# A two-block transformer layer on one core: the ends of the post-norms by halves, and small work re-ordered

## The chip, the cores and the metric

The kernel runs on one core of a Trainium2 chip (trn2). The metric is the device time of one execution in microseconds (us). TensorE (PE) multiplies, VectorE (DVE), ScalarE (ACT) and GpSimd (POOL) work on tiles in SBUF and PSUM, and SyncE (SP) and ScalarE issue DMAs; each engine runs its own stream of instructions, and semaphores order them against each other.

## The reference

Two layers follow each other on x of 1024 tokens by 1024 features. What matters here, first of the first layer, then of the second:

```python
mix = jnp.concatenate([y_rwkv, o.reshape(B, S, DIFF_DIM)], axis=-1).astype(h.dtype)
h = h + rms_norm(mix @ w_out[l], ln_attn_post[l])          # post-norm 0
hn = rms_norm(h, ln_ffn_pre[l])
u = causal_dwconv(hn @ w_up[l], conv_w[l], conv_b[l])
gate, val = jnp.split(u, 2, axis=-1)
f = (jax.nn.gelu(gate, approximate=True) * val) @ w_down[l]
h = h + rms_norm(f, ln_ffn_post[l])                         # post-norm 1
...
h = rms_norm_2(x, norm1[l])
proj = h @ w_in[l]
qa, ka, va, fa, qc, kc, vc, gates = jnp.split(proj, SPLITS, axis=-1)
log_f = jax.nn.log_sigmoid((fa + forget_bias[l]).astype(jnp.float32))
o_a = forgetting_attention(qa, ka, va, log_f)    # scores plus cumsum of log_f, causal softmax
o_b = chunk_band_attention(qc, kc, vc, rel_bias) # a band of keys, with a bias by distance
```

rms_norm(x, g) is x / sqrt(mean(x * x) + 1e-6) * g. So each post-norm needs the mean square of all eight feature tiles before its first tile can be scaled, and the pre-norm behind it needs another one.

## The kernel before

Activations stand with features on the 128 partitions, in KT = 8 tiles of 128 by 1024 tokens. A product is made as three in fp32r: high parts of weights and inputs, and each one's low part with the other's high part. A *unit* is one output tile of 128 features: 8 input tiles x 3 products x 2 halves of 512 tokens = 48 matmuls (`unit_products`). Units are numbered through the program (`U_OUT`, `U_UP`, `U_FA`, `U_QKV2`, ...), and unit n uses weight buffer and PSUM bank pair n % 2. For each unit SyncE loads the weights (`load_w`), ScalarE makes their high part (`split_hi`), GpSimd the low part (`split_lo`); in the second layer's attention VectorE does the latter (`gate_lo`). "Up unit k" below is unit U_UP + k; the "units of the second block" are U_QKV2 + u.

A post-norm runs thus. While TensorE makes the eight tiles of the product (units U_OUT to U_OUT + 7 in the first, `down_products` with its partial sums added into y by `add_one` in the second), ScalarE squares each finished tile into sq (`square_act`) and VectorE adds the squares into ss (`square_sum_dve`). `post_sums_pe` sums ss and the last tile's squares over partitions on TensorE, `stat_root_act` takes the root on ScalarE, `stat_reciprocal` inverts it on VectorE and `spread_pe` spreads it over the partitions on TensorE. Then `post_norm` takes tile after tile: scale (`post_scale`), add to the residual (`post_add`), ScalarE's high part and square (`post_norm_act` through `prep_act`), VectorE's low part (`prep_dve`), while TensorE makes the sums of these squares and the products of the next two units as the tiles come (`paced_units`). The residual's tiles are loaded by SyncE, each released by an addition, and stored again by ScalarE's queue.

Behind the first post-norm GpSimd zeroes y for the down-projection's partial sums and goes on with the low parts of up unit 2 and on. In a chunk of the up-projection VectorE takes each unit out of PSUM times the row factors rstd (L2498), adds two taps of the convolution (L2508) and multiplies gate and value (L2519); ScalarE makes the first tap, the gelu and the high part, and the down-projection's weights are split (`split_down_hi`, `split_down_lo`) before those of up unit 4.

Behind the second post-norm comes a unit of forget gates (U_FA), whose logarithm and running sum take VectorE and ScalarE in turn, and then 24 units that VectorE takes out into stage (L3221, L3224). SyncE's queue holds, in order of u, the weights of unit u and other stores, among them at u = 2 that of rel_d, 32 copies of eight rows.

The attention takes 8 pairs of heads (b), each with 8 query blocks (n). On VectorE a step is, in the order of the code: the reciprocal of the sums, the scaling of both heads' probabilities (`sc`, L2204), the maxima of two steps ahead (L2148), a finished gate unit taken out (`gate_evac`, L2168), the low part of weights (`gate_lo`, L2186), the low part of an output (`low`, L2179) in steps 0 and 5, and copies of TensorE's transposes for the second head (`turned_copy`, L2132). TensorE fills the step with matmuls of 16 gate units (L1954), all into one bank pair, so a unit's first matmul waits until the unit before it is taken out.

## Time and profile before

| | us |
|---|---|
| median of 3 runs (lowest, highest) | 3165.24 (3164.25, 3165.67) |
| the profiled execution: its time | 3167.0 |
| its span, first to last instruction | 3165.3 |
| TensorE busy in it | 3027.9 (96%) |
| VectorE, ScalarE, GpSimd busy | 1525.4, 968.9, 634.3 |

The profile is of one execution. A busy time counts an engine's instructions; what an engine waits for is read from the bracket at a line's end, which gives the idle time before the instruction and what ended it.

### The profile page before, as it was taken

The page shows a single profiled execution, that of the slowest core. Times are in us where ns is not written, and L with a number is a line of the kernel's source. Part 1 is how long each engine was busy: PE and PEld are TensorE (multiplying, and loading weights), DVE is VectorE, ACT ScalarE, POOL GpSimd, SP SyncE. Part 2 cuts the span into 40 slices and gives each one's busy share as a digit, 9 for nine tenths or more (in the row PEclk, how much of TensorE's full clock was granted, in tenths as well). Part 3 has the DMA queues.
Part 4 walks back from the last instruction along what each step waited for, and adds up shares of the span by engine and source line. Part 5 has one row for each costly group of instructions (what it writes and reads, how often), then busy time and mean ns, then how long its engine had stood idle before and what let it go on. Part 6 is the DMA issues. An engine that isn't in the chain of part 4 may idle for free.

```text
span 3165.3 us, 48821 instructions
## 1 busy us (share of the span) xinstructions
PE 3027.9 (96%) x20514; PEld 2431.4 (77%) x20514; DVE 1525.4 (48%) x1859; ACT 968.9 (31%) x1438; POOL 634.3 (20%) x276
## 2 busy tenths in 40 slices
PE   8999988888999999999899999999899999999999
PEld 6877867777788888888678867666688888888887
DVE  3166677722644444445711145555553444444445
ACT  3155555623422222222411143334332211111112
POOL 4311122312321222122143300000022222122211
PEclk9999999999999999999899999999999999999999
DMA  6533410022411111111454533444544310111111
GB/s 206 164 99 108 146 70 25 25 76 62 151 47 40 60 46 46 46 40 40 128 168 129 170 113 116 129 143 128 199 138 137 116 49 31 53 53 53 46 33 67
DMA packets 235008, 292.80 MB, mean 93 GB/s; under 512 B 10057, under 2 KB 182226, under 8 KB 234842
## 3 DMA queue, kind: packets, MB, share of 16 engines
q1 hardware_dynamic: 219866, 243.22, 25.1%
q10 hardware_dynamic: 14976, 47.19, 3.9%
q8 instruction: 126, 2.06, 0.3%
q14 instruction: 40, 0.33, 0.0%
HBM read 209.86 MB, written 80.51 MB: 92 GB/s over the span
## 4 chain that ended last, share of the span: by engine, by line
PE 84%; DVE 6%; issue 5%; ACT 2%; DMA 2%; POOL 1%; SPq 0%; DVEq 0%; ACTq 0%; POOLq 0%
PE ps L369 62%; PE ps L1954 4%; PE ps L541 4%; PE ps L1385 4%; PE ps L2005 2%; PE ps L2024 2%; PE ps L1982 1%; PE ps L1448 1%; PE ps L1985 1%; DMA wraw<-in_w_in 1%; DMA residual<-src 1%; DVE cb L2567 1%; DVE y L2463 1%; DVE stage L2168 0%; PE ps L1426 0%
## 5 line engine op out<-in xcount | busy, mean ns | idle before, releaser
L346 POOL TENSOR_TENSOR wl<-wraw,wh 128x1024 fp32r<-128x1024 f32 x151 | 369.1, 2445 | 1672.0 <-ACT wh L341 1672.0
L369 PE MATMUL ps<-xh,wh 128*128 128x512 f32 x2192 | 683.5, 393 | 12.1 <-POOL wl L346 5.2
L369 PE MATMUL ps<-xl,wh 128*128 128x512 f32 x2192 | 678.1, 391 | 0.0
L369 PE MATMUL ps<-xh,wl 128*128 128x512 f32 x2192 | 677.7, 390 | 0.0
L369 PEld LDWEIGHTS ps<-xh,wh 128*128 128x128 f32 x2192 | 410.1, 189 | 110.9 <-issue 12.0
L369 PEld LDWEIGHTS ps<-xl,wh 128*128 128x128 f32 x2192 | 413.4, 189 | 86.8
L369 PEld LDWEIGHTS ps<-xh,wl 128*128 128x128 f32 x2192 | 413.1, 188 | 86.9
L341 ACT ACTIVATE wh<-wraw 128x1024 fp32r<-128x1024 f32 x167 | 177.0, 1060 | 928.2 <-PE ps L369 860.5
L2463 DVE TENSOR_TENSOR y<-ps,y 128x1024 f32<-128x1024 f32 x208 | 253.3, 1222 | 240.3 <-PE ps L369 240.1
L2366 POOL TENSOR_TENSOR dl<-draw,dh 128x2048 fp32r<-128x2048 f32 x25 | 119.1, 4765 | 521.2 <-ACT dh L2362 521.2
L2508 DVE SCALAR_TENSOR_TENSOR cb<-ub,cols,cb 128x1024 f32<-128x1024 f32 x88 | 130.6, 1484 | 61.1 <-ACT cb L2545 56.0
L369 PE MATMUL ps<-dh,fh 128*128 128x512 f32 x480 | 149.4, 392 | 6.0 <-DVE y L2463 6.0
L369 PE MATMUL ps<-dl,fh 128*128 128x512 f32 x480 | 148.0, 389 | 0.0
L369 PE MATMUL ps<-dh,fl 128*128 128x512 f32 x480 | 147.9, 389 | 0.0
L2498 DVE TENSOR_TENSOR ub<-ps,rstd 128x1024 f32<-128x1024 f32 x44 | 53.9, 1225 | 171.9 <-PE ps L369 171.7
L2567 DVE TENSOR_TENSOR cb<-ps,rstd 128x1024 f32<-128x1024 f32 x32 | 39.2, 1225 | 198.0 <-PE ps L369 194.1
L2148 DVE CUSTOM_DVE_ANT_0 pbuf<-ps,bias 128x640 f32<-128x640 f32 (+7 forms) x128 | 85.5, 705 | 97.5 <-PE ps L1990 49.6
L2362 ACT ACTIVATE dh<-draw 128x2048 fp32r<-128x2048 f32 x25 | 47.8, 1913 | 235.3 <-PE ps L369 235.3
L2005 PE MATMUL ps<-ident,pbuf 128*128 128x128 f32 x528 | 93.8, 286 | 20.2 <-DVE pbuf L2204 9.6
L369 PEld LDWEIGHTS ps<-dh,fh 128*128 128x128 f32 x480 | 89.0, 188 | 29.4 <-DVE y L2463 11.5
L2005 PEld LDWEIGHTS ps<-ident,pbuf 128*128 128x128 f32 x528 | 60.9, 143 | 59.3 <-DVE pbuf L2204 17.1
L369 PEld LDWEIGHTS ps<-dl,fh 128*128 128x128 f32 x480 | 90.1, 188 | 19.0
(345 smaller groups left out, 4402.2 us busy)
## 6 DMA issues: line engine op xcount, KB each, us to landing
wraw<-in_w_up SPq DMA_DIRECT2D x76, 512.0 KB, 3.9
wraw<-in_w_in SPq DMA_DIRECT2D x67, 512.0 KB, 4.2
draw<-in_w_down SPq DMA_DIRECT2D x27, 1024.0 KB, 5.0
residual<-src ACTq DMA_DIRECT2D x32, 512.0 KB, 5.0
proj<-stage SPq DMA_DIRECT2D x30, 512.0 KB, 3.0
qk_hi<-hs ACTq DMA_DIRECT2D x24, 512.0 KB, 2.8
qk_lo<-ls SPq DMA_DIRECT2D x24, 512.0 KB, 2.9
kh<-qk_hi SPq DMA_DIRECT2D x48, 256.0 KB, 6.9
```

The source lines that it names most:

```text
L341: nc.scalar.activation(wh[:, s, :, :], wraw[:, s, :, :], ACT.Copy).then_inc(w_hi, 1)
L346: nc.gpsimd.tensor_tensor(wl[:, s, :, :], wraw[:, s, :, :], wh[:, s, :, :].bitcast(F32), ALU.subtract).then_inc(w_lo, 1)
L369: mm = nc.tensor.matmul(ps[:, bank + h, :], w, x[:, h * HALF:(h + 1) * HALF], start=start and k == 0, stop=stop and k == 2)
L541: return nc.tensor.matmul(to, left, right, **kw)
L1385: ins = mm(ps[:, 2 * fill_slot(u) + h, :], w[:, s, kt, :], x[:, kt, h * HALF:(h + 1) * HALF], start=kt == 0 and part == 0, stop=kt == KT - ...
L1954: ins = mm(ps[:, 6 + h, :], w[:, s, kt, :], x[:, kt, h * HALF:(h + 1) * HALF], start=kt == 0 and part == 0, stop=kt == KT - 1 and part == 2)
L2005: ins = nc.tensor.transpose(ps[:, bank, (k - 4 * g) * P:(k - 4 * g + 1) * P], pbuf[:, (TT * b + n) % 3, m, k * P:(k + 1) * P], ident[:, :])
L2148: a2_dve.done(nc.vector.tensor_tensor_reduce(pbuf[:, step % 3, m, 0:size], ps[:, 2 * m:2 * m + 2, :].rearrange("p a n -> p (a n)")[:, 0:size],
L2366: nc.gpsimd.tensor_tensor(dl[:, :, :], draw[:, :, :], dh[:, :, :].bitcast(F32), ALU.subtract)\
L2463: nc.vector.tensor_tensor(y[:, m, :], bank2(2 + m % 2), y[:, m, :], ALU.add).then_inc(down_added, 1)
L2508: ff1_dve.done(nc.vector.scalar_tensor_tensor(out=cb[:, r, :], in0=ub[:, r, 2 - back:T + 2 - back], scalar=col_at("conv_w", (2 - back) * 2 ...
L2567: nc.vector.tensor_tensor(cb[:, 0, :], bank2((U_UP2 + t) % 2), rstd[:, :], ALU.mult)\
```

## The change

- The last unit of the output projection and the last tile of the last down-projection are made half after half (`half_products`). In the first post-norm ScalarE squares the halves from PSUM and copies the tile to y only behind the root. In the second VectorE adds the halves separately, ScalarE squares them separately, VectorE sums only six tiles and TensorE sums the squares of the last two itself. A root of a constant at the start of that stage loads ScalarE's table.
- In both post-norms VectorE makes the high part of the last tile, and ScalarE only squares it.
- GpSimd zeroes y after the low part of up unit 3 and not before that of unit 2.
- Unit 0 of the second block is taken out before the logarithm is ready (`evict2` holds the loop's old body). The store of rel_d goes from u = 2 to u = 9 to 12, in four parts.
- In the attention a gate unit that ends in a step's second part is taken out in the next step, behind the first scaling; the low part of weights comes behind the step's copies, and the output's low part of step 5 behind the first of them.

```diff
+        def half_products(pe, bank, tiles):
+
+            for h in range(2):
+                for i, (w_hi_, w_lo_, x_hi_, x_lo_) in enumerate(tiles):
+                    for w, x, k in ((w_hi_, x_hi_, 0), (w_hi_, x_lo_, 1), (w_lo_, x_hi_, 2)):
+                        mm = nc.tensor.matmul(ps[:, bank + h, :], w, x[:, h * HALF:(h + 1) * HALF],
+                                              start=i == 0 and k == 0, stop=i == len(tiles) - 1 and k == 2)
+                if h == 0:
+                    mm.then_inc(half_done, 1)
+            return mm
...
+        def square_halves(act, q, half, waits):
+
+            act.wait_ge(ss_done, q - 1)
+            for h, (done, count) in enumerate(waits):
+                act.wait_ge(done, count)
+                ins = nc.scalar.activation(sq[:, q % 2, h * HALF:(h + 1) * HALF], half(h), ACT.Square)
+            ins.then_inc(x_sq, 1)
...
-        def post_sums_pe(pe, q):
+        def post_sums_pe(pe, q, summed=KT - 1):
 
             pe.wait_ge(stat_root, q // KT)
-            pe.wait_ge(ss_done, q + KT - 1)
+            pe.wait_ge(ss_done, q + summed)
             quarter_sums(ss, True, False)
+            if summed < KT - 1:
+                pe.wait_ge(x_sq, q + KT - 1)
+                quarter_sums(sq[:, 0, :], False, False).then_inc(ss_done, 1)
             pe.wait_ge(x_sq, q + KT)
             quarter_sums(sq[:, 1, :], False, True).then_inc(ss_done, 1)
...
+        def evict2(dve, u):
+            n, k = U_QKV2 + u, u % 2
+            dve.wait_ge(mm_done, n + 1)
+            stage_free(dve, u)
...
+                        if m == 0:
+                            for u in evicts:
+                                gate_evac(u)
+                            evicts = []
...
+                    if n == 0 and b:
+                        low(b - 1, 1)
+                    for g in groups_of(b, n):
+                        turned_copy(dve, a2_dve, b, n, 1, g)
+                        if n == 5 and g == groups_of(b, n)[0]:
+                            low(b, 0)
+                    evicts += UNIT_ENDS.get((b, n, 1), ())
+                    if n == TT - 1:
+                        for u in evicts:
+                            gate_evac(u)
+                        evicts = []
+                        if b + 1 < PAIRS:
+                            begin(b + 1)
                     for u in lows:
                         gate_lo(u)
-                    lows = []
-                    if n == 0 and b:
-                        low(b - 1, 1)
-                    if n == 5:
-                        low(b, 0)
-                    for g in groups_of(b, n):
-                        turned_copy(dve, a2_dve, b, n, 1, g)
-                    for u in UNIT_ENDS.get((b, n, 1), ()):
-                        gate_evac(u)
-                    lows += [u for part in range(2) for u in UNIT_ENDS.get((b, n, part), ())]
-                    if n == TT - 1 and b + 1 < PAIRS:
-                        begin(b + 1)
+                    lows = [u for part in range(2) for u in UNIT_ENDS.get((b, n, part), ())]
...
                 if kt + 1 < KT:
+                    if k == 0 and kt + 1 == KT - 1:
+                        dve.wait_ge(evac_done, U_OUT + KT)
                     post_scale(dve, kt + 1)
+                else:
+                    dve.wait_ge(added, KT * (k + 1))
+                    dve.wait_ge(x_hi, r0 + kt)
+                    nc.vector.tensor_scalar(xh[:, kt, :], src[:, kt % 2, :], col(pre_gain, kt), None, ALU.mult)\
+                        .then_inc(x_hi, 1)
                 prep_dve(dve, r0 + kt, q0 + kt, pre_gain)
...
+                if kt < KT - 1:
+                    prep_act(act, r0 + kt, q0 + kt, pre_gain, (added, KT * k + kt + 1))
+                else:
+                    act.wait_ge(added, KT * (k + 1))
+                    square_act(act, q0 + kt, src[:, kt % 2, :])
...
+                if behind and m == KT - 1:
+                    mm = half_products(pe, 4 + 2 * (m % 2),
+                                       [(hi[:, kt, m * P:(m + 1) * P], lo[:, kt, m * P:(m + 1) * P],
+                                         fh[:, par, kt, :], fl[:, par, kt, :]) for kt in range(2)])
+                for kt in range(0 if behind and m == KT - 1 else 2):
...
-            for m in range(KT):
+            for m in range(KT if squares is None else KT - 1):
                 add_one(dve, d, m)
-                if squares is not None:
-                    if m:
-                        square_sum_dve(dve, squares + m - 1)
+                if squares is not None and m:
+                    square_sum_dve(dve, squares + m - 1)
+            if squares is not None:
+                for h, (done, count) in enumerate(((half_done, 2), (down_done, KT * (d + 1) + 1))):
+                    part = slice(h * HALF, (h + 1) * HALF)
+                    dve.wait_ge(done, count)
+                    nc.vector.tensor_tensor(y[:, KT - 1, part], ps[:, 6 + h, :], y[:, KT - 1, part], ALU.add)\
+                        .then_inc((half_added, down_added)[h], 1)
...
+            nc.scalar.activation(small[:, 6:7], small[:, 0:1], ACT.Sqrt, bias=small[:, 0:1], scale=1.0 / D)\
+                .then_inc(root_table, 1)
+            for m in range(KT - 1):
                 act.wait_ge(down_added, KT * d + m + 2)
                 square_act(act, q0 + m, y[:, m, :])
+            square_halves(act, q0 + KT - 1, lambda h: y[:, KT - 1, h * HALF:(h + 1) * HALF],
+                          ((half_added, 1), (down_added, KT * (d + 1) + 1)))
...
+                if 9 <= u < 9 + REL_STORES:
+                    copies = REL_COPIES // REL_STORES
                     sp.wait_ge(rel_filled, 1)
-                    sp.dma_start(rel_d, rel[:, :].rearrange("h (o n) -> h o n", o=1)
-                                 .to_broadcast([FOX_HEADS, REL_COPIES, REL_ROW])).then_inc(rel_stored, 16)
+                    sp.dma_start(rel_d[:, (u - 9) * copies:(u - 8) * copies, :],
+                                 rel[:, :].rearrange("h (o n) -> h o n", o=1)
+                                 .to_broadcast([FOX_HEADS, copies, REL_ROW])).then_inc(rel_stored, 16)
...
+            for k in range(2, 6):
+                if k == 4:
+                    for kt in range(KT):
+                        nc.gpsimd.memset(y[:, kt, :], 0.0).then_inc(y_zero, 1)
+                    split_down_lo(pool, 0)
+                split_lo(pool, U_UP + k, k % 2)
+            with pool.Fori(1, DOWN1 - 1) as c:
...
+                if kt < KT - 1:
+                    act.wait_ge(mm_done, n + 1)
+                    nc.scalar.activation(y[:, kt, :], bank2(n % 2), ACT.Copy).then_inc(evac_done, 1)
+                    act.wait_ge(evac_done, n + 1)
+                    square_act(act, 8 + kt, y[:, kt, :])
+                else:
+                    square_halves(act, 8 + kt, lambda h: ps[:, 2 * (n % 2) + h, :], ((half_done, 1), (mm_done, n + 1)))
+            stat_root_act(act, 1)
+            nc.scalar.activation(y[:, KT - 1, :], bank2((U_UP - 1) % 2), ACT.Copy).then_inc(evac_done, 1)
             split_hi(act, U_UP + 1, 1)
-            stat_root_act(act, 1)
...
+            n, s = U_UP - 1, (U_UP - 1) % 2
+            pe.wait_ge(w_lo, n + 1)
+            pe.wait_ge(evac_done, n - 1)
+            half_products(pe, 2 * s, [(wh[:, s, kt, :], wl[:, s, kt, :], xh[:, kt, :], xl[:, kt, :])
+                                      for kt in range(KT)]).then_inc(mm_done, 1)
             post_sums_pe(pe, 8)
...
-            post_sums_pe(pe, 24)
+            post_sums_pe(pe, 24, KT - 2)
...
             nc.vector.tensor_scalar(cneg[:, :], fa[:, :], 0.0, None, ALU.min).then_inc(fa_dve, 1)
+            evict2(dve, 0)
```

## Rows read from the trace of the kernel before

**Rows 1.** The page: busy time of each engine in the span.
```profile
PE 3027.9 (96%) x20514; PEld 2431.4 (77%) x20514; DVE 1525.4 (48%) x1859; ACT 968.9 (31%) x1438; POOL 634.3 (20%) x276
```
**Rows 2.** Timeline, first post-norm: start, duration, engine, line, operation, count [idle before <- releaser].
```profile
776.32 1.02 ACT L2926 ACTIVATE y<-ps 128x1024 f32<-128x1024 f32 x1 [7.75 <-PE ps L369]
...
778.49 0.64 PE L387 MATMUL ps<-sq,ones 128*32 128x256 f32 x8 [1.63 <-ACT sq L378]
...
783.10 1.22 DVE L2318 TENSOR_TENSOR y<-y,ps 128x1024 f32<-128x1024 f32 x1 [1.57 <-PE ps L413]
```
**Rows 3.** Timeline, from the last tile of that post-norm to up unit 2.
```profile
814.85 0.64 PE L387 MATMUL ps<-sq,ones 128*32 128x256 f32 x8 [0.46 <-ACT sq L378]
...
815.23 7.22 POOL L2836 MEMSET y<- 128x1024 f32 x8 [33.43 <-DVE xl L442]
...
818.66 1.06 ACT L341 ACTIVATE wh<-wraw 128x1024 fp32r<-128x1024 f32 x1 [2.63 <-DMA wraw<-in_w_up]
...
822.41 2.35 POOL L346 TENSOR_TENSOR wl<-wraw,wh 128x1024 fp32r<-128x1024 f32 x1
...
823.60 5.55 DVE L2508 SCALAR_TENSOR_TENSOR cb<-ub,cols,cb 128x1024 f32<-128x1024 f32 x2 [1.42 <-ACT cb L2545]
...
824.82 1.22 PE L369 MATMUL ps<-xh,wh 128*128 128x512 f32 x2 [3.75 <-POOL wl L346]
...
831.72 2.61 DVE L2508 SCALAR_TENSOR_TENSOR cb<-ub,cols,cb 128x1024 f32<-128x1024 f32 x2 [1.42 <-ACT cb L2545]
```
**Rows 4.** Timeline: first matmuls of up units 3 and 4, low part of unit 4.
```profile
838.26 0.62 PE L369 MATMUL ps<-xh,wh 128*128 128x512 f32 x2
...
843.16 3.37 POOL L346 TENSOR_TENSOR wl<-wraw,wh 128x1024 fp32r<-128x1024 f32 x1
...
849.14 0.61 PE L369 MATMUL ps<-xh,wh 128*128 128x512 f32 x2
```
**Rows 5.** Timeline, second post-norm: last tile's addition and square, root, first scale.
```profile
1524.33 1.23 DVE L2463 TENSOR_TENSOR y<-ps,y 128x1024 f32<-128x1024 f32 x1 [0.36 <-PE ps L369]
...
1525.59 1.06 ACT L378 ACTIVATE sq<-y 128x1024 f32<-128x1024 f32 x1 [1.66 <-DVE y L2463]
...
1528.82 0.47 ACT L456 ACTIVATE root<-ps,small 128x256 f32<-128x256 f32 x1 [0.88 <-PE ps L387]
...
1533.26 1.22 DVE L2318 TENSOR_TENSOR y<-y,ps 128x1024 f32<-128x1024 f32 x1 [2.18 <-PE ps L413]
```
**Rows 6.** Two lines with 512-wide operations from PSUM: count, duration min/median/max in ns.
```profile
L2086 ACT ACTIVATE ost<-ps x14: 597/598/601, 1850.1 to 2228.9; 128x512 fp32r<-128x512 f32 x14
...
L2179 DVE TENSOR_TENSOR ost_lo<-ps,ost x14: 682/684/686, 1863.0 to 2233.9; 128x512 fp32r<-128x512 f32 x14
```
**Rows 7.** Timeline, first units of the second block.
```profile
1574.78 8.28 SPq L334 DMA_DIRECT2D wraw<-in_w_in  x2
...
1584.09 0.74 PE L369 MATMUL ps<-xh,wh 128*128 128x512 f32 x2 [1.32 <-DVE stage L3221]
...
1593.08 1.06 ACT L341 ACTIVATE wh<-wraw 128x1024 fp32r<-128x1024 f32 x1 [7.95 <-DMA wraw<-in_w_in]
...
1596.73 0.72 PE L369 MATMUL ps<-xh,wh 128*128 128x512 f32 x2 [1.43 <-POOL wl L346]
```
**Rows 8.** TensorE's waits in the attention (1828 to 2258): total us, times, longest.
```profile
PE ps L2005 <- DVE pbuf L2204: 8.4, 14, 1.0
PE ps L2005 <- DVE pt L2132: 7.1, 11, 1.1
```
**Rows 9.** Timeline, attention: four of TensorE's transposes that waited.
```profile
1906.53 0.66 PE L2005 MATMUL ps<-ident,pbuf 128*128 128x128 f32 x4 [0.30 <-DVE pbuf L2204]
...
2053.98 0.41 PE L2005 MATMUL ps<-ident,pbuf 128*128 128x128 f32 x2 [1.11 <-DVE pt L2132]
...
2103.53 0.66 PE L2005 MATMUL ps<-ident,pbuf 128*128 128x128 f32 x4 [0.85 <-DVE pbuf L2204]
...
2107.91 0.30 PE L2005 MATMUL ps<-ident,pbuf 128*128 128x128 f32 x1 [0.34 <-DVE pt L2132]
```

More of the change, by code:

```diff
@@ L46 @@
 REL_COPIES = 32
+REL_STORES = 4
 VECTORS = [
@@ L298, in build_program @@
         x_sq = sem("x_sq")
+        half_done = sem("half_done")
+        half_added = sem("half_added")
+        root_table = sem("root_table")
         x_lo = sem("x_lo")
@@ L1866, in a2_names @@
                         dve.append(f"xl{b - 1}1")
-                    if n == 5:
-                        dve.append(f"xl{b}0")
                     for m in range(2):
                         pe += [f"t{b}{n}{m}{g}" for g in groups_of(b, n)]
-                        (dve if m else act).extend(f"pt{b}{n}{m}{g}" for g in groups_of(b, n))
+                        copies = [f"pt{b}{n}{m}{g}" for g in groups_of(b, n)]
+                        if m and n == 5:
+                            copies.insert(1, f"xl{b}0")
+                        (dve if m else act).extend(copies)
                     if more:
@@ L2192, in a2_program_dve @@
                 dve.wait_ge(stage_stored[s], STAGES1 + 16 * 4)
-            lows = []
+            lows, evicts = [], []
             begin(0)
@@ L2393, in down_products @@
                 down_bank_free(pe, d, m, behind)
-                for kt in range(2):
+                if behind and m == KT - 1:
[3 more added lines that the diff above has]
+                for kt in range(0 if behind and m == KT - 1 else 2):
                     mm = three_products(4 + 2 * (m % 2), hi[:, kt, m * P:(m + 1) * P], lo[:, kt, m * P:(m + 1) * P],
@@ L2834, in _ @@
             pool.wait_ge(x_lo, 16)
-            for kt in range(KT):
-                nc.gpsimd.memset(y[:, kt, :], 0.0).then_inc(y_zero, 1)
-            with pool.Fori(0, DOWN1 - 1) as c:
+            for k in range(2, 6):
[5 more added lines that the diff above has]
+            with pool.Fori(1, DOWN1 - 1) as c:
                 for k in range(2, 6):
@@ L3037, in _ @@
             out_first(pe, (7, 3))
-            for n in range(U_OUT + 1, U_UP):
+            for n in range(U_OUT + 1, U_UP - 1):
                 unit_products(pe, n, n % 2)
+            n, s = U_UP - 1, (U_UP - 1) % 2
[3 more added lines that the diff above has]
+                                      for kt in range(KT)]).then_inc(mm_done, 1)
             post_sums_pe(pe, 8)
@@ L3215, in _ @@
                 .then_inc(fa_dve, 1)
-            for u in range(QKV2):
-                n, k = U_QKV2 + u, u % 2
-                dve.wait_ge(mm_done, n + 1)
-                stage_free(dve, u)
-                if u % 12 < 4:
-                    nc.vector.scalar_tensor_tensor(out=stage[:, k, :], in0=bank2(n % 2), scalar=0.125, in1=rstd[:, :],
-                                                   op0=ALU.mult, op1=ALU.mult).then_inc(evac_done, 1)
-                else:
-                    nc.vector.tensor_tensor(stage[:, k, :], bank2(n % 2), rstd[:, :], ALU.mult)\
-                        .then_inc(evac_done, 1)
+            for u in range(1, QKV2):
+                evict2(dve, u)
             a2_program_dve(dve)
```

16 lines of the change are left out of this document (6 added, 10 removed).

## The prediction

> **What bounds the kernel now.** I read the page's busy line first: TensorE is busy for 96% of the span [rows 1], so time comes only from removing waits of TensorE or putting waits in front of it. So I listed TensorE's waits by releaser and then opened the timeline at the places the diff touches. Five stretches hold waits of a microsecond or more: the chain behind the last output-projection unit [rows 2], the entry to the up-projection [rows 3, 4], the same chain after the last down-projection [rows 5], the first projection units of the second block [rows 7], and, as many small waits, the attention of the second block [rows 8, 9]. Elsewhere units follow each other every 10.88 us (838.26 to 849.14 in [rows 4]) with no gap, and the diff leaves them alone.
>
> Durations below come from the profiled execution (span 3165.3, 3167.0 with what lies around it); the median of the runs shown is 3165.24, so I subtract the sum from that median.
>
> **First statistic chain.** Now, after TensorE's last product, ScalarE copies the last tile out of PSUM (1.02 at 776.32), squares it, and only then TensorE's sums start, 778.49 [rows 2]. That is 2.17 us from the end of the products. After: the first half is squared while TensorE makes the second half, and after the last product only one half-wide square from PSUM stands there. No row shows that square; the nearest are a 512-wide ScalarE copy from PSUM, 0.60 [rows 6], and the full-width 1.06 (the square in [rows 5]) as the upper end. I take 0.60 plus the 0.05 that passes before the sums, so 1.52 earlier. The copy still has to be made, but behind the root: it is hidden behind reciprocal, spread and the first tiles, and its only readers are the scale of tile 7 and the bank's next unit, both over 8 us later; were that cover gone it would cost its 1.02. A weight split that stood between square and root also moves behind the root; worth up to 0.1. I take 1.6 for the first scale (783.10 now, [rows 2]); bounds 1.1 to 1.9.
>
> **Last tile of the post-norm.** ScalarE squares at once, VectorE makes the high part. In the first post-norm TensorE stands 0.46 waiting for that square [rows 3]; the square now comes a whole ScalarE operation earlier, so the wait goes, in the second about 0.1. But in the first it buys nothing by itself, since what follows is set by a DMA: the split of up unit 2 waits until 818.66 for its weights [rows 3], and the copy of the row factors is queued behind it on ScalarE. I count 0 there and 0.1 in the second.
>
> **Entry to the up-projection.** GpSimd zeroes eight tiles of y (815.23, 7.22 us) and only then splits unit 2's low part (822.41 to 824.76); TensorE stands 3.75 for it [rows 3]. After, the zeroing follows unit 3's split. The weights of unit 2 are loaded behind the post-norm's loads, which are released by its additions; all of that starts 1.6 earlier, so I let them land 1.6 earlier: high split 817.1 to 818.1, low split done 820.5 (2.35 us). TensorE would resume at about 820.5 instead of 824.82. It can't keep all of that 4.3, because unit 4's low part comes from a longer chain: row factors, evict, two taps of the convolution on VectorE (823.60), product, down-weights' split, then 843.16 to 846.53 [rows 4]. That chain starts 1.6 earlier. Its two taps take 5.55 now, 2.61 where GpSimd is quiet [rows 3]: both stand behind a GpSimd split. After, unit 2's split is over before the first tap starts (822.0), so only unit 3's split is met: 0.9 off. Unit 4's weights are then ready at 846.53 - 1.6 - 0.9 = 844.0, TensorE has ended unit 3 at 820.5 + 2 x 10.88 = 842.3, waits 1.7, and starts unit 4 at 844.1 instead of 849.14 [rows 4]. **5.1 us**, the first chain's 1.6 included. After its wait of 3.75 TensorE came back at half speed (a first pair of 1.22 against 0.62 in [rows 3, 4]); after one of about 1 I take it at the full speed, as it was at 778.49 after a pause of 1.63 (0.64 for the eight sums there, [rows 2]). If not, the first six pairs cost some 0.4 each more, 2.4, and all but 0.7 of that ends inside the 1.7. Bounds: 1.0 (no DMA shift, rival 1) to 6.0 (both taps free).
>
> The zeroing now runs from about 825.5 to 833, beside two taps and a product on VectorE. In [rows 3] the first tap was issued at 823.60 and its 1.28 ended only after the split's end at 824.76: it waited for the whole instruction. The Trainium skill, "SBUF — State Buffer", section "Who interferes with whom", says that VectorE with two SBUF inputs contends with a GpSimd instruction that reads SBUF and not with one that only writes. By that rule the zeroing costs nothing; if it blocked as the split does, the sum would be 2.7 smaller. The trace of before agrees for the split; it doesn't show the zeroing beside a two-input operation.
>
> **Second statistic chain.** From VectorE's last addition at 1524.33 to the root at 1528.82, 4.49 us, and to the first scale at 1533.26 [rows 5]. Now: an addition of 1.23, a square of 1.06, then TensorE's sums of ss (which waited for VectorE's seventh sum) and of the last tile in a row, 2.17. After: the half-wide addition (0.68, the 512-wide row in [rows 6]) finds VectorE busy with the sixth sum and the first half, so it starts some 0.2 late; half-wide square 0.60; sums of ss and tile 6 are done by then, and the last tile's 0.7 remain. 0.2 + 0.7 + 0.6 + 0.7 + 0.1 of handing over = 2.3 against 4.49: 2.2. The loading of the root's table, now beside the sums, would sit on this shorter path; the dummy root at the stage's start puts it where ScalarE is idle, at no cost (1.28 if it were not). TensorE, idle for less time, may run its spread (2.1 us of it now) at the full speed; up to 0.9 more. I take 2.6, bounds 1.8 to 3.2, and with the last tile's 0.1 **2.7 us**.
>
> **First units of the second block.** TensorE stands 1.32 at 1584.09 because the evict of unit 0 is queued on VectorE behind the forget gates' logarithm and scan; done early, the wait goes. It stands 1.43 at 1596.73 for a low part whose weights were issued at 1574.78 behind the store of rel_d and reached ScalarE at 1593.08, 18.3 us later [rows 7]. With that store moved to u = 9 to 12 in four parts the load is issued first and lands about 10 us before it is needed. **2.75 us**, bounds 1.3 (only one goes) to 2.8. The parts come each behind the load of their own u; the next load follows a unit (10.88) later. A fourth of 18.3, 4.6, fits between; so they cost 0.
>
> **Attention of the second block.** TensorE waits here 8.4 us for scaled probabilities in 14 places and 7.1 for VectorE's copies of transposes in 11 [rows 8]. I went through them by what VectorE did just before. In step 5 of each of the first four pairs the weights' low split and the output's low part stand before the copy: 1.11 as at 2053.98, four times, 4.4 [rows 9]. In pairs 4 to 6 the same place costs 0.34 (2107.91), three times, 1.0. After, both come behind a copy, and TensorE's output products (over 2 us in that step) cover the split. An evict stands before the scaling at 1906.53 (0.30, twice) and 2103.53 (0.85, three times) [rows 9]; after, only the second half's scaling is behind it. The 0.30 go, 0.6; of 0.85 about 0.5 goes, since the next filling product needs that evict itself, 1.5. **7.5 us.** The other waits stay: in step 0 the low split only moves from before the copy to before the next scaling, which is what TensorE waits for there, and at step 7 the evict stays. Bounds: 2 (rival 2) to 9.
>
> Sum: 5.1 + 2.7 + 2.75 + 7.5 = 18.05, so 3165.24 - 18 = **3147.2**. The extra instructions (half-wide ones, eight more sums) all lie in the stretches counted.
>
> **Rivals.**
> 1. *The DMAs don't move.* The load at 818.66 comes at the end of a crowded stretch of loads and stores. If it lands as now, unit 2's low part is ready at 822.2, the taps start as now and only 1 of the 5.1 is left: 3151.3. For it: VectorE's additions wait there for a store; against: each transfer is released by an addition that moves.
> 2. *The attention's waits come back.* VectorE does the same work in another order, so a wait removed at a copy may return at the next scaling, as in step 0. 2 of 7.5 left: 3152.7. Against: the outputs' products cover that place in step 5.
> 3. *The zeroing blocks VectorE.* 0.90 a tile (7.22 / 8), met by three two-input operations: 2.7 back, 3149.9.
> 4. *Slower: the four stores each cost what the whole one did.* If its price is that of its eight source rows and not of its bytes, a load and a part hold the queue for the 18.3 us of [rows 7] in each unit of 10.88: 7.4 of backlog a unit, 29.7 after four. Less the unit or so (10.88) that a load has to spare, TensorE waits 18.8 against 18 saved: 3166, and more if the other stores of that queue have no room either. It decides from about 18 us a part. Against: a part moves a quarter of the bytes.
>
> **How the numbers follow.** Forecast 0.52, rival 1 0.15, rival 2 0.14, rival 3 0.10, rival 4 0.03; 0.06 for several small losses that leave under 6 us. The forecast's own range is 3143 (18 plus its upper bounds, 0.9 + 0.5 + 0.05 + 1.5, and 1 for the run) to 3150. The whole range is 3142 to 3155: up to 3155 it takes in rivals 1 to 3 singly; about 0.12 is left above it and 0.06 below. A measurement here tells 0.2% (6.3 us) from no change: faster 0.91, within it 0.06, slower 0.03.
>
> **What would show it.** Right: the gap before up unit 2's first product under 2 us and unit 4 some 5 us earlier against the stage's start; addition to root about 2.3 in the second chain; no wait at the second block's units 2 and 3; the copies' waits in the attention down from 7.1 to below 2, the scalings' from 8.4 to about 6. Wrong: the high split of up unit 2 later than 35.6 us after the first scale (818.66 - 783.10 now), taps stretched beside the zeroing, ScalarE waiting for weights around u = 10 to 13, or new waits for scaled probabilities in step 6.

## The result, and the profile after

| | before | after |
|---|---|---|
| median of four runs | 3165.45 us (3164.25 to 3168.26) | 3145.76 us (3140.76 to 3150.17) |
| ratio, 95% interval | | 0.9934 (0.992 to 0.9949) |
| profiled execution, span | 3167.0, 3165.3 | 3150.17, 3148.2 |

Faster by 19.7 us; 3147.2 had been forecast. The same kernel measured again (e5) gave 3145.91. The profiled execution is the slowest of the first four runs, so the two spans differ by 17.1 only. The page's busy line of the changed kernel, against [rows 1]:

```profile
PE 3031.0 (96%) x20522; PEld 2434.7 (77%) x20522; DVE 1522.6 (48%) x1861; ACT 967.0 (31%) x1439; POOL 636.2 (20%) x276
```

TensorE is busy for 3.1 us more than before although it makes only eight small products more: some of its work ran slower, and the rows below show where. To place the 17.1 us I read eight landmarks from the two timelines and subtracted them pairwise, so that a stretch is charged with its own time alone:

| from the landmark above to | start before | start after | stretch before | after | gained |
|---|---|---|---|---|---|
| sums of ss, first chain | 776.22 | 777.41 | 776.22 | 777.41 | -1.19 |
| first product of up unit 4 | 849.14 | 844.62 | 72.92 | 67.21 | 5.71 |
| seventh addition of the last down-projection | 1521.61 | 1517.23 | 672.47 | 672.61 | -0.14 |
| second chain's first scale | 1533.26 | 1525.83 | 11.65 | 8.60 | 3.05 |
| first row maximum of the attention | 1829.94 | 1819.19 | 296.68 | 293.36 | 3.32 |
| last pair, its values' transposes | 2223.99 | 2203.01 | 394.05 | 383.82 | 10.23 |
| first product behind the attention | 2267.27 | 2250.30 | 43.28 | 47.29 | -4.01 |
| end of the span | 3165.3 | 3148.2 | 898.03 | 897.90 | 0.13 |

The four stretches with edits gained 5.71 + 3.05 + 3.32 + 10.23 = 22.3; the last pair of the attention gave 4.0 back, and nothing that the diff touches explains the 1.2 ahead of the first chain.

**First chain.** Its timeline in the changed kernel, against [rows 2]:

```profile
777.51 0.60 ACT L400 ACTIVATE sq<-ps 128x512 f32<-128x512 f32 x1 [4.78 <-PE ps L374]
778.16 0.64 PE L410 MATMUL ps<-sq,ones 128*32 128x256 f32 x8
...
781.18 1.15 PE L439 MATMUL ps<-root,spread_even 64*128 64x256 f32 x4 [2.38 <-DVE root L487]
782.12 1.07 PE L439 MATMUL ps<-root,spread_odd 64*128 64x256 f32 x4
783.23 1.22 DVE L2361 TENSOR_TENSOR y<-y,ps 128x1024 f32<-128x1024 f32 x1 [2.10 <-PE ps L439]
```

The half-wide square from PSUM takes the 0.60 that was taken for it, and the sums stand 0.75 behind those of ss (778.16 - 777.41) instead of 2.27. But the spread's two halves take 1.15 and 1.07, TensorE's lower level of 1.2 GHz, where other profiles show 0.70 and 0.60 for the same products.

**Entry to the up-projection**, against [rows 3, 4]:

```profile
816.01 1.06 ACT L345 ACTIVATE wh<-wraw 128x1024 fp32r<-128x1024 f32 x1 [1.14 <-PE ps L384]
...
821.11 0.70 PE L384 MATMUL ps<-xh,wh 128*128 128x512 f32 x2 [1.19 <-DVE ub L2565]
822.38 4.62 DVE L2575 SCALAR_TENSOR_TENSOR cb<-ub,cols,cb 128x1024 f32<-128x1024 f32 x2 [1.42 <-ACT cb L2612]
...
825.87 7.22 POOL L2907 MEMSET y<- 128x1024 f32 x8
829.56 2.61 DVE L2575 SCALAR_TENSOR_TENSOR cb<-ub,cols,cb 128x1024 f32<-128x1024 f32 x2 [1.42 <-ACT cb L2612]
844.62 0.73 PE L384 MATMUL ps<-xh,wh 128*128 128x512 f32 x2 [1.47 <-POOL wl L350]
```

Unit 2 now waits 1.19, and for the evict of unit 0 instead of for its low part (3.75 before). The split at 816.01 waits for TensorE and no longer for a DMA. The first pair of taps meets one GpSimd split (4.62, was 5.55); the second pair, beside the zeroing, is not stretched at all (2.61). Unit 4 waits 1.47 for its low part; 1.7 had been forecast.

**Second chain**, against [rows 5]:

```profile
1519.51 1.28 DVE L2532 TENSOR_TENSOR y<-ps,y 128x512 f32<-128x512 f32 x2
1520.29 1.17 ACT L400 ACTIVATE sq<-y 128x512 f32<-128x512 f32 x2 [0.73 <-DVE y L2532]
1521.51 0.64 PE L410 MATMUL ps<-sq,ones 128*32 128x256 f32 x8 [0.59 <-ACT sq L400]
1522.21 0.47 ACT L482 ACTIVATE root<-ps,small 128x256 f32<-128x256 f32 x1 [0.76 <-PE ps L410]
1524.53 0.70 PE L439 MATMUL ps<-root,spread_even 64*128 64x256 f32 x4 [2.38 <-DVE root L487]
1525.83 1.22 DVE L2361 TENSOR_TENSOR y<-y,ps 128x1024 f32<-128x1024 f32 x1 [1.36 <-PE ps L439]
```

TensorE's last product ends at 1519.92, and the root begins 2.29 later. No table load stands on ScalarE, and the spread runs at the full speed.

**First units of the second block**, against [rows 7]. The evict of unit 0 is the first row; the split of u = 3, the second, waits for TensorE and not for its weights:

```profile
1566.03 1.21 DVE L2169 SCALAR_TENSOR_TENSOR stage<-ps,rstd 128x1024 f32<-128x1024 f32 x1
1575.50 1.06 ACT L345 ACTIVATE wh<-wraw 128x1024 fp32r<-128x1024 f32 x1 [2.12 <-PE ps L384]
```

Behind its wait for fa at 1564.27 TensorE has no other until the attention's first products. The stretch gained 3.3: the two waits of 1.32 and 1.43, and some 0.6 besides, which is TensorE's own busy time. These are the stretches from the wait for fa to the first row maximum, before and after; a row of this view gives the length, the busy time and count of TensorE, of its weight loads, of VectorE, ScalarE and GpSimd, then the granted clock, the DMA share and GB/s:

```profile
1571.60:1829.94 258.34, 254.61 (x1126) 209.98 (x1126) 34.48 (x28) 48.84 (x49) 97.83 (x45) 1.00 0.48 150
1564.27:1819.19 254.92, 253.95 (x1126) 210.15 (x1126) 34.47 (x28) 48.92 (x49) 99.78 (x45) 1.00 0.48 151
```

The same 1126 products took 0.66 less. [rows 7] show the first pair behind each of the two waits at 0.74 and 0.72, where a pair in the stream takes 0.62 [rows 4].

**Attention**, TensorE's waits from 1812 to 2242 (total, times, longest), against [rows 8]:

```profile
PE ps L2032 <- DVE pbuf L2241: 4.9, 9, 0.6
...
PE ps L2032 <- DVE pt L2159: 1.6, 4, 0.4
```

3.5 and 5.5 us of waits are gone, 9.0; the stretch ahead of the last pair gained 10.2. Before and after, from the first row maximum to the last pair:

```profile
1829.94:2223.99 394.05, 373.62 (x2184) 264.19 (x2183) 216.59 (x531) 155.28 (x350) 0.00 (x0) 1.00 0.43 129
1819.19:2203.01 383.82, 372.69 (x2184) 264.11 (x2183) 216.96 (x531) 155.18 (x350) 0.00 (x0) 1.00 0.44 132
```

TensorE's idle time fell from 20.4 to 11.1, 9.3, and its busy time by the other 0.9. In the last pair, which has no filling products, windows of the same view show a clock that fell:

```profile
2206.00:2216.00 10.00, 6.99 (x38) 3.76 (x34) 6.45 (x22) 5.12 (x18) 0.00 (x0) 0.77 1.00 362
2216.00:2226.00 10.00, 9.40 (x38) 6.66 (x38) 5.40 (x15) 3.59 (x11) 0.00 (x0) 0.50 1.03 418
2226.00:2236.00 10.00, 8.67 (x46) 5.68 (x46) 5.26 (x15) 4.57 (x11) 0.00 (x0) 0.70 0.08 32
2236.00:2246.00 10.00, 6.77 (x46) 4.72 (x44) 5.88 (x16) 3.14 (x8) 0.00 (x0) 0.83 0.00 0
```

A window of 10 us with clock c was at the lower level for 20 x (1 - c) us. Cut into windows of 2 us from the pair's start, the changed kernel's last pair was there for 23.9 us and that of before for 13.6. That is where the 4.0 us went.

### The profile page after: what moved, and what is told of

Its sections match the earlier page's. It is cut to its first block, busy times and chain, and to the rows that moved or that the text cites. A ratio compares the mean times of both kernels' runs of the same rounds, so it can differ in the third digit from the quotient of the medians.

```text
span 3148.2 us, 48840 instructions
## 1 busy us (share of the span) xinstructions
PE 3031.0 (96%) x20522; PEld 2434.7 (77%) x20522; DVE 1522.6 (48%) x1861; ACT 967.0 (31%) x1439; POOL 636.2 (20%) x276
## 4 chain that ended last, share of the span: by engine, by line
PE 86%; DVE 6%; issue 4%; ACT 2%; DMA 1%; POOL 0%; DVEq 0%; SPq 0%; ACTq 0%
PE ps L384 62%; PE ps L1981 5%; PE ps L567 4%; PE ps L1411 4%; PE ps L2032 2%; PE ps L2051 2%; PE ps L2009 1%; PE ps L1474 1%; PE ps L2012 1%; DMA residual<-src 1%; DVE cb L2634 1%; DVE y L2521 1%; PE ps L1452 0%; DVE src L2371 0%; PE ps L2017 0%
## 5 line engine op out<-in xcount | busy, mean ns | idle before, releaser
L384 PEld LDWEIGHTS ps<-dh,fl 128*128 128x128 f32 x480 | 90.1, 188 | 19.0
```

What stands on the lines that cost most here:

```text
L384: mm = nc.tensor.matmul(ps[:, bank + h, :], w, x[:, h * HALF:(h + 1) * HALF], start=start and k == 0, stop=stop and k == 2)
```

## The experiments

**e1 to e4: the four parts, each alone in the kernel before.** Their edits are the hunks of the diff that belong together, with their order lists and semaphores; the telling lines of each:

```
e1  +                        if m == 0:
    +                            for u in evicts:
    +                                gate_evac(u)
    ...
    +                        if n == 5 and g == groups_of(b, n)[0]:
    +                            low(b, 0)
e2  +            evict2(dve, 0)
    ...
    +                if 9 <= u < 9 + REL_STORES:
e3  +            half_products(pe, 2 * s, [(wh[:, s, kt, :], wl[:, s, kt, :], xh[:, kt, :], xl[:, kt, :])
    ...
    +            post_sums_pe(pe, 24, KT - 2)
e4  +            for k in range(2, 6):
    +                if k == 4:
    +                    for kt in range(KT):
    +                        nc.gpsimd.memset(y[:, kt, :], 0.0).then_inc(y_zero, 1)
```

> The kernel before with only the re-ordered small work of the second block's attention (VectorE's low part behind a copy in step 5, evicts behind the first half's scaling, the weights' low split at the end of a step). By the prediction's sum 7.5 us faster; by the waits that left the trace of the changed kernel (8.4 to 4.9 for scaled probabilities, 7.1 to 1.6 for VectorE's copies, 0.3 for evicts) 9.3 us faster. Rival 2, the waits come back at the next scaling: 2 us faster. Second rival, from the trace after: the waits go, but TensorE's clock falls to half in the last pair and gives 2 to 3 us of it back, as in the profile after, where 10 us at 2216 to 2226 show a clock of 0.50: 6 to 7 us faster.

> The kernel before with only the early evict of the second block's unit 0 and the four quarter stores of rel_d at u = 9 to 12. By the prediction's sum 2.75 us faster; with the half-speed products that followed the two waits, which the prediction did not count, 3.4 us. Rival 4, each store costs what the whole one does: 0 to 1 us slower. The evict alone: 1.3 faster.

> The kernel before with only the two post-norms' edits: halves, squares from PSUM, TensorE sums two tiles' squares, VectorE makes the last high part, the root's table loaded early; zeroing, units and attention as before. By the prediction's sum 1.6 for the first chain and 2.7 for the second, 4.3 us faster. Rival 1, the transfers at the entry do not move with the first scale: 2.7 faster, and up unit 2's high split stays at 818.7 plus or minus 0.3 from the span's start. By the trace after, first chain 1.1 and second 3.1: 4.2.

> The kernel before with only GpSimd's zeroing of y moved behind up unit 3's split. Unit 2's low part is then ready at 822.1 instead of 824.8, and TensorE's bound for unit 4 is 843.9; unit 4's own chain, which begins at the row factors, gives 844.6 to 846.5 instead of TensorE's 849.1. So 2.6 to 4.5 us faster, 3.5 by the middle; 5.7 is what the whole change shows at that place, the rest being the first chain's. Rival 3, the zeroing blocks VectorE's taps: 2.7 less, about 1 us faster, and the two taps beside the zeroing take over 3.5 us instead of 2.6.

| part alone | ratio to before (95%) | medians, us | its own stretch, us, from its trace |
|---|---|---|---|
| e1 attention | 0.9968 (0.9957 to 0.998) | 3153.98, 3164.88: -10.9 | first maximum to last pair 384.21 (before 394.05): -9.8 |
| e2 units | 0.999 (0.9981 to 0.9998) | 3161.55, 3164.88: -3.3 | second scale to first maximum 293.44 (296.68): -3.2 |
| e3 halves | 0.9979 (0.997 to 0.9987) | 3158.46, 3164.88: -6.4 | sums of ss to unit 4 69.46 (72.92): -3.5; seventh addition to second scale 8.47 (11.65): -3.2 |
| e4 zeroing | 0.9994 (0.9985 to 1.0003) | 3162.70, 3164.88: -2.2 | sums of ss to unit 4 69.84 (72.92): -3.1 |

The four medians add up to 22.8. The stretches agree with the times within the intervals, and they tell more: the attention's 9.8 leaves rival 2 (2 us) out, and e2's 3.2 leaves rival 4 out. From the first maximum to the last pair all nine profiles with the new attention took 383.8 to 384.3, and all five with the old one 393.7 to 394.2. e4 alone is not told from no change by its time, only by its stretch.

Against what was expected, e1 and e3 gained more (10.9 where 7.5 and 9.3 stood, 6.4 for 4.3) and e4 less (2.2 for 3.5, which its interval holds). Not all of e3's first 3.5 is its own: e2, whose entry is the old one, took 70.78 there. The granted clock was at the lower level for 3.4 us around the start of up unit 2 in e2 and e3, and for 6.8 in the profile of before. Against e2 the gain is 1.3.

e1 and e2 hold the old entry to the up-projection unaltered, and there the high split of unit 2 waits for TensorE, 33 us after the first scale, where [rows 3] show it waiting for a DMA until 35.6 after it. From e1:

```profile
814.79 1.06 ACT L341 ACTIVATE wh<-wraw 128x1024 fp32r<-128x1024 f32 x1 [1.14 <-PE ps L369]
...
820.02 5.66 POOL L346 TENSOR_TENSOR wl<-wraw,wh 128x1024 fp32r<-128x1024 f32 x2
```

So the DMA of [rows 3] is late in some executions and not in others. The split's end at 815.85 helped e1 nothing, since GpSimd was zeroing y until 820.05. In e3, e6 and e7 the split came 35.2 after the first scale, each time behind the DMA: when the load lands varies from run to run, by 2 us or more, in the old and in the new kernel. In e3, where the first scale alone came earlier, the split began at 816.99 and not at the 818.7 that rival 1 would have kept.

**e5: the changed kernel again**, on the chip of e6 to e8.

> The changed kernel, unaltered, on the chip of the next three runs. 3145.8 by the first four runs, 19.7 us faster than before; the four parts one by one add up to 21.8 (10.9 attention, 3.3 units, 6.4 halves, 2.2 zeroing, from the medians). If the parts help each other or hide each other by more than 3 us, this run is outside 18 to 24 us faster.

3145.91 us, ratio 0.9939 (0.9926 to 0.9953): 19.3 us faster by the ratio (14.9 to 23.4), 17.2 by the medians of that chip (3163.09 for the kernel before). The parts' medians add up to 22.8; the 21.8 above is a slip in adding. So the ratio lies within the 18 to 24 and the medians just outside, and these times don't tell whether the parts take some 3 us from each other. Its last pair took 45.09, with 17.1 us at the lower clock.

**e6: four of the eight tiles zeroed by an instruction that reads SBUF.**

```
-                        nc.gpsimd.memset(y[:, kt, :], 0.0).then_inc(y_zero, 1)
+                        if kt < 4:
+                            nc.gpsimd.memset(y[:, kt, :], 0.0).then_inc(y_zero, 1)
+                        else:
+                            pool.wait_ge(y_zero, kt)
+                            nc.gpsimd.tensor_copy(y[:, kt, :], y[:, 0, :]).then_inc(y_zero, 1)
```

> The changed kernel with the last four of the eight tiles of y zeroed by GpSimd copying the first one (an instruction that reads SBUF), so that copies instead of zeroings run beside VectorE's second pair of taps. If an instruction that only writes is what leaves VectorE alone, as the unstretched taps beside the zeroing suggest (2.61 for two), the two taps take over 3.5 us here and the chain of up unit 4 is later by as much, 1 to 3 us on the whole. If GpSimd doesn't hold VectorE up at all there, because what stretched the taps in the kernel before was something in the split alone, the taps stay at 2.61 and the time is the changed kernel's within 1 us, but for what the copies take longer than zeroing.

```profile
827.59 4.11 DVE L2575 SCALAR_TENSOR_TENSOR cb<-ub,cols,cb 128x1024 f32<-128x1024 f32 x2 [1.42 <-ACT cb L2612]
827.60 6.98 POOL L2911 COPY y<-y 128x1024 f32<-128x1024 f32 x4
...
831.74 1.94 DVE L2586 TENSOR_TENSOR cb<-cb 128x1024 f32<-128x1024 f32 x1
...
836.66 4.61 POOL L2420 TENSOR_TENSOR dl<-draw,dh 128x2048 fp32r<-128x2048 f32 x1 [2.08 <-ACT dh L2416]
...
844.70 0.72 PE L384 MATMUL ps<-xh,wh 128*128 128x512 f32 x2 [3.50 <-POOL wl L350]
```

The same two taps take 4.11 beside copies and 2.61 beside zeroing, and unit 4 waits 3.50 instead of 1.47. The copies' own length has no part in that: they end at 834.58, and GpSimd then stands 2.08 for ScalarE's high part of the down-weights, which follows the two taps and their product (1.94, beside the zeroing 1.22). From the first tap to unit 4 it is 17.11 here (844.70 - 827.59) and 15.06 in the changed kernel (844.62 - 829.56), 2.05 more. 3149.3 us, ratio 0.9948 (0.9933 to 0.9964): later than e5 by the medians, though the intervals overlap; the rows decide. It is as the Trainium skill, "SBUF — State Buffer", section "Who interferes with whom", has it: VectorE with two SBUF inputs contends with a GpSimd instruction that reads SBUF and not with one that only writes it.

**e7: rel_d stored whole behind u = 9.**

```
-REL_STORES = 4
+REL_STORES = 1
```

> The changed kernel with rel_d stored whole behind u = 9 instead of in four parts. If the price of a store is that of its bytes (768 KB, about four times a part) the load behind it waits for some 7 us beyond its unit and a load has about 10.9 to spare: the changed kernel's time within 1 us, no wait of TensorE at units 9 to 13. Rival 4, a store costs the same whole or in parts, so that one store is better than four: also no wait, but then the transfer share in each unit behind a quarter store in the changed kernel would be near 1 throughout, and it is 0 at 1630 to 1632. If the whole store does hold the queue for 18.3 us and the load has less to spare than thought, up to 7.4 us slower.

3145.07 us, ratio 0.9938 (0.9923 to 0.9953): the changed kernel's time. At u = 9 the store's division does not matter; what four parts would have cost at u = 2 was not tried. In the changed kernel a load and a quarter are over before the next load is issued; windows behind the first quarter, of 2 us:

```profile
1628.00:1630.00 2.00, 2.00 (x10) 1.65 (x10) 0.16 (x1) 0.10 (x1) 0.00 (x0) 1.00 0.34 132
1630.00:1632.00 2.00, 2.00 (x11) 1.65 (x10) 1.06 (x1) 1.86 (x2) 0.96 (x1) 1.00 0.00 0
```

**e9: no dummy root** ahead of the last down-projection.

```
-            nc.scalar.activation(small[:, 6:7], small[:, 0:1], ACT.Sqrt, bias=small[:, 0:1], scale=1.0 / D)\
-                .then_inc(root_table, 1)
```

> The changed kernel without the dummy root at the start of the last down-projection stage. If it hides the load of the root's table, as the prediction put it, a table load of 1.28 stands on ScalarE in the second chain between the last half's square and the root, or just ahead of the root beside TensorE's sums; the end of the products to the root grows from 2.3 to between 2.9 and 3.6, and the time by 0.6 to 1.3. If no table has to be loaded there, nothing changes.

```profile
1516.70 1.28 DVE L2532 TENSOR_TENSOR y<-ps,y 128x512 f32<-128x512 f32 x2
...
1518.67 1.28 ACT L482 ACT_TABLE_LOAD   x1
1518.70 0.64 PE L410 MATMUL ps<-sq,ones 128*32 128x256 f32 x8 [0.59 <-ACT sq L400]
1519.96 0.47 ACT L482 ACTIVATE root<-ps,small 128x256 f32<-128x256 f32 x1
```

The load comes back and the root is 3.26 behind the first half's addition instead of 2.70, 0.56 later: the rest of 1.28 lies beside the sums. 3146.27 us, ratio 0.9944 (0.9929 to 0.9959), is not told from the changed kernel.

**e8, e10, e11, e12: the clock in the last pair.** If TensorE is given short transposes of a constant where it waits (their results are overwritten by the real transposes of the same bank), does the clock stay up?

```
+            def warm(b, n, m, g, count):
+                bank = held[b, n, m, g] = turn_bank(TURN_BANK[b, n, m, g], f"{b}{n}{m}{g}")
+                for _ in range(count):
+                    nc.tensor.transpose(ps[:, bank, 0:P], ident[:, :], ident[:, :])
...
+                    if b == PAIRS - 1 and WARM[n] and (b, n, 0, 0) not in held:
+                        warm(b, n, 0, 0, WARM[n])
                     if n + 2 < TT:
                         scores(b, n + 2)
```

e8 has them at each wait of the last pair and 14 ahead of each spread. e10 has them in steps 0 to 4 only, more of them ahead of step 1's scaled probabilities and of the output products; ahead of the spreads as well; and GpSimd makes unit 4's low part before that of the down-weights:

```
-                if k == 4:
-                    split_down_lo(pool, 0)
                 split_lo(pool, U_UP + k, k % 2)
+                if k == 4:
+                    split_down_lo(pool, 0)
```

e11 is the changed kernel with e10's transposes in the last pair alone, e12 the kernel before with the same.

> The changed kernel with short TensorE transposes of a constant put in front of waits: 14 between the sums and the spread of both post-norm chains, and 2 to 6 at waits of the attention's last pair, which has no products to fill them; their results are overwritten. In the profiles so far the granted clock of the last pair falls to 0.50 for 7 to 12 us behind a stretch in which TensorE is busy for 70 to 75%, and the first chain's spread is at half speed in three profiles of six. If that idleness is what lowers the clock, it stays at 1.00 in both places: 3 to 5 us in the last pair, 0 or 0.9 in the chain, 3 to 6 us faster than the changed kernel. If the clock falls all the same, the transposes stand in the way of real products: 0 to 3 us slower than the changed kernel.

(The "7 to 12 us" in this expectation and in e12's were misjudged from windows of 10 us; counted as above they are 13.6 to 23.9. The "some 3 us" that e10's expectation gives for e8 are 6.8.)

> The changed kernel with the extra transposes of the run before last kept only where TensorE waits in the last pair's steps 0 to 4 (more of them ahead of step 1's wait for scaled probabilities and of the output products, none in steps 5 to 7), those ahead of the two spreads kept, and GpSimd making up unit 4's low part before the first down-projection weights' low part. In the run before last the clock still fell for some 3 us behind two real waits of 1.2, and steps 5 to 7 took 20.1 instead of 17.9 us because of the transposes. If the idleness lowers the clock and the transposes are free where TensorE waits, the last pair takes 41 to 43 us instead of 45 to 47, the wait of 1.47 at up unit 4 goes, the first chain's spread is at full speed: 3 to 7 us faster than the changed kernel, 3139 to 3143. If the transposes cost what the clock gives back, 0 to 1.5 us.

> The changed kernel with only the last pair's extra transposes of the run before (steps 0 to 4); spreads and GpSimd's order as in the changed kernel. If the clock in the last pair is most of what that run gained, 5 to 7 us faster than the changed kernel, 3139 to 3141; if the wait of 1.47 at up unit 4 and the spreads made most of it, 1 to 3 us.

> The kernel before with only the same transposes in the last pair. The clock falls there in the kernel before as well (7 to 12 us at or near 0.50 in its profiles and those of its single parts), so if it has nothing to do with the change, 3 to 6 us faster than before. If it is the shorter waits of the re-ordered attention that let the transposes keep the clock, 0 to 2 us faster.

| kernel | median, us | ratio to before (95%) | last pair, us | of it at the lower clock |
|---|---|---|---|---|
| before | 3165.45 | | 43.28 | 13.6 |
| e2, e3, e4 (old attention) | | | 47.31, 44.86, 45.31 | 23.9, 13.6, 17.1 |
| changed | 3145.76 | 0.9934 (0.992 to 0.9949) | 47.29 | 23.9 |
| e1 (new attention) | | | 43.28 | 13.6 |
| e5, e6, e7, e9 (new attention) | | | 45.09, 47.36, 45.15, 45.23 | 17.1, 23.9, 17.1, 17.1 |
| e8 | 3144.47 | 0.9935 (0.9922 to 0.9949) | 44.73 | 6.8 |
| e10 | 3137.76 | 0.9923 (0.9909 to 0.9936) | 40.28 | 0 |
| e11 | 3138.49 | 0.9917 (0.9905 to 0.993) | 42.27 | 3.4 |
| e12 | 3160.68 | 0.9988 (0.9979 to 0.9996) | 40.65 | 0 |

The last pair takes 43.3 to 47.4 us without the transposes and 40.3 to 42.3 with the right ones, in the old kernel as in the new: what it loses to the clock is no effect of the change. e8, which had been expected to gain 3 to 6 us on the changed kernel, gained 1.4 by the medians: the clock still fell for 6.8 us, and from step 3's 16 output products to the pair's end it took 21.75 us (2224.13 to 2245.88). e10, without transposes in steps 5 to 7, took 19.48 there (2217.86 to 2237.34), as did the kernel before, which has none (2247.79 to 2267.27), all at a clock of 1.00. So e8's transposes in the last steps stood in front of real work. e10's windows of the last pair:

```profile
2197.00:2207.00 10.00, 8.97 (x64) 6.07 (x65) 5.88 (x23) 6.25 (x17) 0.00 (x0) 1.00 0.80 294
2207.00:2217.00 10.00, 8.66 (x66) 6.59 (x64) 8.02 (x23) 5.15 (x12) 0.00 (x0) 1.00 1.02 403
2217.00:2227.00 10.00, 7.41 (x53) 5.26 (x52) 7.66 (x21) 6.22 (x16) 0.00 (x0) 1.00 0.36 147
2227.00:2237.00 10.00, 7.29 (x65) 5.69 (x67) 4.49 (x12) 1.85 (x6) 0.00 (x0) 1.00 0.01 2
```

e12 shows the gain by itself, 4.6 us by the medians, 1.3 to 6.6 by the interval. e10 and e11 are the fastest of the kernels here, some 8 and 7 us under the changed one by the medians of separate comparisons, whose intervals overlap. On e10's own chip its five runs (3136.96 to 3141.53) all lie under the four of e9 (3146.02 to 3146.36), which is the changed kernel but for the dummy root. e10's wait at unit 4 is gone too, but between e10 and e11 the runs don't decide.

## Why the prediction was right, and where it was off

The mechanism was right in each part but one, the DMA at the entry to the up-projection, and no rival came true. The sizes were off in both directions.

- **First chain, 1.6.** From the sums of ss to the first scale before, e2: 6.88, 6.73; after, in e3 and e6: 4.96, all with a spread that began at the full speed. With the spread at or near the lower speed: 7.49 and 7.50 (e1, e4) against 5.82, 5.81 and 5.90 (changed, e7, e9); e5, with 5.51, lies between. So 1.6 to 1.9 at like speed; the two profiles side by side show 1.06, because their spreads differ. The step that took the clock as given was the loose one, here and in the last pair.
- **Last tile, 0 and 0.1.** The wait of 0.46 is gone. The second's 0.1 isn't found: first scale to the wait for fa is 38.34 before (1533.26 to 1571.60) and 38.44 after (1525.83 to 1564.27).
- **Entry, 5.1 with the chain.** 5.71 between the two profiles; 4.6 from the mean of four profiles with the old entry (70.78 to 72.92, in before, e1, e2 and e12) to that of five with the new one (67.21 to 68.18, in changed, e5, e7, e9 and e11): the size was right. The step "what follows is set by a DMA" was not: the load came 35.2 to 35.6 behind the first scale in four profiles and held the split no later than 33.9 in the others, and wherever the zeroing stood in its old place it was GpSimd that held unit 2. Rival 1 did not come: in e3 the load moved with the first scale. A late load costs the new kernel a little: in e7 unit 2 waits for its low part instead of the evict, and unit 4 comes at 68.18 against 67.2 to 67.3.
- **Zeroing and VectorE.** No cost: rival 3 is out by the 2.61 beside the zeroing. Its working held for an instruction that reads: in e6 two taps and their product were stretched, and unit 4 came 2.05 later against the first tap, where the rival put 2.7 for zeroing.
- **Second chain, 2.6.** 3.05 between the profiles, 3.18 in e3: products to root 2.29 (2.3 forecast), and the spread at the full speed, which had been put at "up to 0.9 more", came. The dummy root is worth 0.56 there, not 1.28.
- **First units, 2.75.** 3.3, and 3.2 in e2: the waits as counted, and 0.66 of TensorE's busy time that went with them. The "half-speed products" that e2's expectation put there are not it: the granted clock was 1.00 throughout. Rival 4 is out: e7 shows that not even the whole store costs anything at u = 9.
- **Attention, 7.5.** 10.2, and 9.8 in e1: the term that was sized worst. The 1.11, 0.34 and 0.30 went as counted; the 0.85 went whole, three times, 1.05 more than counted, since the next filling product did not wait for the evict as thought; a wait of 0.96 (2134.14) shrank to 0.61 and an evict's of 0.54 to 0.31, 0.6, which had not been counted; and TensorE's busy time for the same products fell by 0.93. A wait priced by its idle time alone was priced too low. Rival 2 is out.
- **What was not in the sum.** 4.0 us in the last pair by the clock in the profiled execution. Over the profiles the new attention's last pair took 43.3 to 47.4 and the old one's 43.3 to 47.3, so it is a matter of the run. That the forecast of the median came within 1.4 us is in part luck: the edits were worth more than the sum, 22.3 against 18.05 in the two profiles, and the runs kept less, 19.7, with an interval of 16.1 to 25.3 that holds both. Where the remaining 2.6 went for the median can't be told from one profile each; starts ahead of the first chain lie between 773.17 and 777.41 over the profiles of old and new kernels, without an edit there.

## What to carry to other kernels

On a TensorE that is busy for 96%, the small waits named in the trace added up, and their sum came near the time. Price each wait by the work that stands in front of what it waits for, in the queue of the engine that does that work, and count it as gone when that work moves behind. Some of TensorE's own busy time went with the waits, 0.66 and 0.93 us here. Before a term rests on a DMA's landing or a product's speed in one execution, look whether the same code shows it in another. A stage without filling products lost 3 to 7 us to the clock here, and transposes without use in its waits won most of them back, but only where the engine really waits.

## What the runs showed of the hardware

The granted clock of the last pair fell without a long pause. In the changed kernel it fell at 2211.48, behind waits of 0.82 and 1.06 us and within one of 0.96:

```profile
2203.01:2211.48 8.47, 6.10 (x47) 3.97 (x45) 4.11 (x19) 4.89 (x14) 0.00 (x0) 1.00 0.73 257
2211.48:2231.96 20.48, 17.59 (x68) 11.39 (x70) 11.77 (x32) 7.99 (x20) 0.00 (x0) 0.50 0.77 305
```

TensorE was busy for 6.10 of the 8.47 us ahead of the fall. With the transposes in place (e10) the clock stayed at 1.00 through later windows of 7.41 and 7.29 busy of 10, where the longest wait was 0.83. So nearly the same busy share was seen at both levels, and the runs don't settle what makes the clock fall. The Trainium skill, "TensorE: Matmul & The Clock Gate", section "A second HAM failure mode: psum-queue depth-cycling", tells of such falls from short pauses between groups of matmuls. The last pair agrees, with pauses of at most 1.06 us ahead of the fall.

GpSimd's four copies beside VectorE's two-input operations took 6.98 us (the first 1.04, the others 1.92 each) and its zeroing 0.90 a tile (7.22 / 8), with 1024 elements in each partition. A table load on ScalarE took 1.28 and the root began 0.01 behind it (e9).
